# Splitting the units next to a norm into 384 + 384 columns in a two-layer transformer trunk

### Which function is being tuned?

```python
def rmsnorm(x, g):
    return x * lax.rsqrt(jnp.mean(x * x, axis=-1, keepdims=True) + EPS) * g
def modulate_in(x, g, shift, scale):
    return rmsnorm(x, g) * (1 + scale) + shift
def trunk_layer(xl, xc, ...):
    xl = xl + 0.5 * ml[2] * swiglu(modulate_in(xl, g[0], ml[0], ml[1]), f_in[0], f_out[0])
    xc = xc + 0.5 * mc[2] * swiglu(modulate_in(xc, g[0], mc[0], mc[1]), f_in[0], f_out[0])
    ol, oc = token_mixer(modulate_in(xl, g[1], ml[3], ml[4]), modulate_in(xc, g[1], mc[3], mc[4]), ...)
    xl = xl + ml[5] * ol
    xl = xl + 0.5 * ml[8] * swiglu(modulate_in(xl, g[2], ml[6], ml[7]), f_in[1], f_out[1])
    ...                                   # the context alike, in the first layer
# after both layers: rmsnorm(xl, g_final)
```

### What does the change do?

Halves of 768 tokens become columns 0 to 384 and 384 to 768. The second half then holds 128 latent and 256 context columns, so its affine step and its update are two instructions each (`by_kind`). In `after`, the second half's steps move to later chunks, the second sum moves from step 3 to step 6 of the first pair, and LAG becomes (7, 5); this also holds for norms of 512 tokens, whose columns stay 256 + 256. The first pair's results lie in the slots as 384 + 384 like other units, so `is_flat` goes. The last layer's first mixer pair, which needs 512 columns, is worked as 384 + 128.

```diff
-LAG = (4, 5)
+LAG = (7, 5)
 def halves(tokens):
-    return ((0, LAT, 0), (LAT, TOK, 1)) if tokens == TOK else ((0, LAT // 2, 0), (LAT // 2, LAT, 0))
+    return ((0, EVEN), (EVEN, TOK)) if tokens == TOK else ((0, LAT // 2), (LAT // 2, LAT))
+def by_kind(a, b):
+    return [(max(a, lo), min(b, hi), k) for k, (lo, hi) in enumerate(spans(TOK)) if max(a, lo) < min(b, hi)]
...
 # ScalarE, make_y
-    act.activation(buf[:, a:b], sq[m % 2][:, a:b], ACT.Identity,
-                   bias=mod_vec[:, k, shift + m:shift + m + 1],
-                   scale=scale1[:, k, m:m + 1]).then_inc(sems["affine"], 1)
+    for lo, hi, k in by_kind(a, b):
+        ins = act.activation(buf[:, lo:hi], sq[m % 2][:, lo:hi], ACT.Identity,
+                             bias=mod_vec[:, k, shift + m:shift + m + 1],
+                             scale=scale1[:, k, m:m + 1])
+    ins.then_inc(sems["affine"], 1)
 # ScalarE, down_last
 def after(m):
-    if m < 2:
-        second_square(m)
     if m == 2:
+        second_square(0)
+    if m == 5:
+        second_square(1)
         split_hi(p, i, 1, p.next_kc)
-    if m == 4:
+    if m == 7:
         root(p.tokens, 1)
 # VectorE, down_last (update() loops over by_kind)
 def after(m):
-    if m == 0:
+    if m == 2:
         second_update(0)
         split_lo(p, i, 0, p.next_kc)
-    if m == 1:
+    if m == 5:
         second_update(1)
-    if m == 2:
+    if m == 6:
         add_square(1)
-    if m == 3:
         split_lo(p, i, 1, p.next_kc)
-    if m == 6:
+    if m == 8:
         invert_root(p.tokens, 1)
 # TensorE, first pair after a norm
-parts = [h for h in halves(p.tokens) if h[1] <= tokens]
-for half, (a, b, _) in enumerate(parts):
+parts = [(a, min(b, tokens)) for a, b in halves(p.tokens)]
+for half, (a, b) in enumerate(parts):
     for step in range(LAG[half] + p.kc):
-        if half == 0 and step == 3 and pair0:
+        if half == 0 and step == 6 and pair0:
             norm_reduce(p.tokens, 1)
...
-                mm = product(s, k, p.kc, rhs_hi, rhs_lo, [(a, b, a)])
+                mm = product(s, k, p.kc, rhs_hi, rhs_lo, [(a, b, LAT * half if tokens == TOK else a)])
```

More of the change, by code:

```diff
@@ L365, in halves, with of_unit, like_unit @@
     def halves(tokens):
-        return ((0, LAT, 0), (LAT, TOK, 1)) if tokens == TOK else ((0, LAT // 2, 0), (LAT // 2, LAT, 0))
+        return ((0, EVEN), (EVEN, TOK)) if tokens == TOK else ((0, LAT // 2), (LAT // 2, LAT))
+    def by_kind(a, b):
+        return [(max(a, lo), min(b, hi), k) for k, (lo, hi) in enumerate(spans(TOK)) if max(a, lo) < min(b, hi)]
     def even_spans(tokens):
         return ((0, EVEN, 0), (EVEN, TOK, LAT)) if tokens == TOK else ((0, LAT, 0),)
-    def of_unit(s, tokens, flat):
-        if flat or tokens < TOK:
+    def of_unit(s, tokens):
+        if tokens < TOK:
             return slot[s][:, 0:tokens]
         return slot[s].rearrange("p (b c) -> p b c", b=2)[:, :, 0:EVEN]
[L380 to L386, removed]
+    def like_unit(tile, tokens):
+        return tile if tokens < TOK else tile.rearrange("p (b c) -> p b c", b=2)
     def kinds(tokens):
@@ L508, in _ @@
                         fetch(p, i, s)
-            for half, (a, b, _) in enumerate(halves(LAT)):
+            for half, (a, b) in enumerate(halves(LAT)):
                 sp.wait_ge(sems["final"], DC * (half + 1))
@@ L633, in normalize @@
             def normalize(tokens):
-                a, b, _ = halves(tokens)[1]
+                a, b = halves(tokens)[1]
                 norms[0] += 1
@@ L686, in root @@
             def root(tokens, half):
-                a, b, _ = halves(tokens)[half]
+                a, b = halves(tokens)[half]
                 t.wait("norm_sum")
@@ L695, in make_y @@
                 shift = mod_chunk(layer, 3 * norm)
-                for half, (a, b, k) in enumerate(halves(tokens)):
+                for half, (a, b) in enumerate(halves(tokens)):
                     for m in range(DC):
@@ L741, in body @@
                     act.wait_ge(sems["unit_done"], 2 * i + (p.first + 1))
-                    act.activation(like_unit(act_buf[:, 0:n], n, is_flat(p, i)), of_unit(0, n, is_flat(p, i)), ACT.Silu).then_inc(sems["slot_free0"], 1)
+                    act.activation(like_unit(act_buf[:, 0:n], n), of_unit(0, n), ACT.Silu).then_inc(sems["slot_free0"], 1)
                     split_hi(p, i, 0, ahead)
@@ L785, in down_last @@
                 i, s0 = p.pairs - 1, ssq_made[0]
-                (a0, b0, _), (a1, b1, _) = halves(p.tokens)
+                (a0, b0), (a1, b1) = halves(p.tokens)
                 for s in range(2):
@@ L822, in body @@
                         unit = z[:, bass.ds(2 * i + s, 1), 0:tokens].rearrange("p u t -> p (u t)")
-                        act.activation(like_unit(unit, tokens, is_flat(p, i)), of_unit(s, tokens, is_flat(p, i)), func).then_inc(sems[slot_free[s]], 1)
+                        act.activation(like_unit(unit, tokens), of_unit(s, tokens), func).then_inc(sems[slot_free[s]], 1)
                         split_hi(p, i, s, ahead)
@@ L1076, in make_y @@
             def make_y(tokens, after=None):
-                (a0, b0, _), (a1, b1, _) = halves(tokens)
+                (a0, b0), (a1, b1) = halves(tokens)
                 for m in range(DC + 1):
@@ L1121, in body @@
                         dve.wait_ge(sems["y_lo"], y_made[0])
-                    flat = is_flat(p, i)
-                    dve.tensor_tensor(like_unit(hid_buf[:, 0:n], n, flat), like_unit(act_buf[:, 0:n], n, flat), of_unit(1, n, flat),
+                    dve.tensor_tensor(like_unit(hid_buf[:, 0:n], n), like_unit(act_buf[:, 0:n], n), of_unit(1, n),
                                       ALU.mult).then_inc(sems["slot_free1"], 1)
@@ L1189, in update @@
                 def update(s, half):
-                    lo, hi, k = parts[half]
+                    a, b = parts[half]
                     m = 2 * i + s
-                    at = LAT * half
-                    return dve.scalar_tensor_tensor(x[:, m, lo:hi], slot[s][:, at:at + hi - lo], gates[:, k, m:m + 1], x[:, m, lo:hi],
-                                                    ALU.mult, ALU.add)
+                    for lo, hi, k in by_kind(a, b):
+                        at = LAT * half + lo - a
+                        ins = dve.scalar_tensor_tensor(x[:, m, lo:hi], slot[s][:, at:at + hi - lo], gates[:, k, m:m + 1], x[:, m, lo:hi],
+                                                       ALU.mult, ALU.add)
+                    return ins
                 def add_square(half):
-                    lo, hi, _ = parts[half]
+                    lo, hi = parts[half]
                     dve.wait_ge(sems["square"], q0 + 2 * i + 1 + 2 * half)
@@ L1546, in run_last @@
                 i = p.pairs - 1
-                (a0, c0, _), (a1, c1, _) = halves(p.tokens)
+                (a0, c0), (a1, c1) = halves(p.tokens)
                 for s in range(2):
```

### What does the profiler show before the change?

One profiled execution on the slowest core, in us unless ns is written; L12 is line 12 of the kernel. 1 busy time (PEld: TensorE's weight loads), 2 busy tenths in 40 slices (PEclk: granted clock), 3 DMA queues, 4 the chain that ended last, 5 costly groups with the idle time before them and its releaser, 6 DMA issues.

```text
span 2987.6 us, 40119 instructions
## 1 busy us (share of the span) xinstructions
PE 2813.4 (94%) x14866; PEld 2539.3 (85%) x14866; DVE 1714.7 (57%) x2888; ACT 853.4 (29%) x1145; POOL 290.7 (10%) x279
## 2 busy tenths in 40 slices
PE   6999999989987799999999899999997987899998
PEld 5999999979844589999999799999986944688887
DVE  7766667669636557766776772222247737633334
ACT  3221122241345442211222422112233256432222
POOL 0000000015322110000000100000004223000000
PEclk8999999999997899999999999999998998999999
DMA  5333233321211013333332232111212311123232
GB/s 205 103 130 131 94 133 125 122 72 56 60 32 46 29 43 124 115 133 107 119 133 107 78 112 72 63 57 63 73 54 86 81 27 41 57 91 104 87 103 80
DMA packets 63377, 264.97 MB, mean 89 GB/s; under 512 B 8881, under 2 KB 11825, under 8 KB 53681
## 3 DMA queue, kind: packets, MB, share of 16 engines
q1 hardware_dynamic: 50608, 180.17, 18.4%
q0 software_dynamic: 11520, 75.11, 7.7%
q10 hardware_dynamic: 1152, 8.39, 0.7%
HBM read 252.89 MB, written 2.10 MB: 85 GB/s over the span
## 4 chain that ended last, share of the span: by engine, by line
PE 83%; DVE 9%; ACT 4%; issue 2%; POOL 1%; DMA 1%; ACTq 0%; SPq 0%; DVEq 0%; POOLq 0%
PE ps L1525 75%; DVE conv_acc L1260 2%; PE ps L1716 1%; PE ps L1782 1%; POOL e_sb L631 1%; DVE w_lo L1008 1%; PE ps L1764 1%; DVE rstd L1061 1%; PE ps L1724 1%; DVE nmax L1366 1%; DMA x<-in_xT 1%; PE ps L1747 1%; DVE y_hi L1097 1%; DVE e_sb L1393 1%; DVE mod_start_acc L1458 1%
## 5 line engine op out<-in xcount | busy, mean ns | idle before, releaser
L1525 PE MATMUL ps<-y_hi,w_hi 128*128 128x384 f32 (+2 forms) x3184 | 906.8, 348 | 71.8 <-DVE w_lo L1008 34.3
L1525 PE MATMUL ps<-y_hi,w_lo 128*128 128x384 f32 (+2 forms) x3184 | 894.8, 344 | 0.0
L1525 PE MATMUL ps<-y_lo,w_hi 128*128 128x384 f32 (+2 forms) x3184 | 894.2, 344 | 0.0
L1525 PEld LDWEIGHTS ps<-y_hi,w_hi 128*128 128x128 f32 x3184 | 583.3, 190 | 114.3 <-issue 44.8
L678 ACT ACTIVATE w_hi<-w_raw 128x1024 fp32r<-128x1024 f32 (+1 forms) x290 | 326.6, 1128 | 1037.1 <-PE ps L1525 1037.1
L1525 PEld LDWEIGHTS ps<-y_lo,w_hi 128*128 128x128 f32 x3184 | 587.1, 190 | 22.3
L1525 PEld LDWEIGHTS ps<-y_hi,w_lo 128*128 128x128 f32 x3184 | 586.8, 190 | 21.0 <-issue 0.5
L1008 DVE TENSOR_TENSOR w_lo<-w_raw,w_hi 128x1024 fp32r<-128x1024 f32 (+1 forms) x290 | 386.2, 1332 | 304.1 <-ACT w_hi L678 300.8
L1023 DVE SCALAR_TENSOR_TENSOR mod_acc<-mod_raw,cact,mod_acc 128x256 f32<-128x256 f32 x896 | 360.1, 477 | 0.0
L1525 PE MATMUL ps<-h_hi,w_hi 128*128 128x384 f32 (+2 forms) x1254 | 354.0, 341 | 0.0
L1525 PE MATMUL ps<-h_hi,w_lo 128*128 128x384 f32 (+2 forms) x1254 | 351.4, 339 | 0.0
(11 more groups left out here) (171 smaller groups left out, 1970.9 us busy)
## 6 DMA issues: line engine op xcount, KB each, us to landing
w_raw<-in_w_up SPq DMA_DIRECT2D x176, 512.0 KB, 3.7
mod_raw<-in_w_mod POOLq DMA_DIRECT2D x64, 1024.0 KB, 5.1
w_raw<-in_w_down SPq DMA_DIRECT2D x64, 704.0 KB, 4.1
w_raw<-in_w_in SPq DMA_DIRECT2D x36, 512.0 KB, 3.6
mod_start<-in_w_mod ACTq DMA_DIRECT2D x8, 1024.0 KB, 22.1
w_raw<-in_w_out SPq DMA_DIRECT2D x16, 512.0 KB, 4.1
stack<-qk_hi SPq DMA_DIRECT2D x48, 96.0 KB, 2.1
band<-in_rpb POOLq DMA_DIRECT2D x16, 224.0 KB, 6.6
```

The source lines that it names most:

```text
L1525: mm = pe.matmul(slot[s][:, at:at + b - a], w[s][:, k, :], r[:, k, a:b], start=(opens and n == 0), stop=(closes and n == 2))
```

### What were the times without the change?

| what | us |
|---|---|
| time, median of 3 (lowest to highest) | 2988.89 (2987.81 to 2989.41) |
| profiled execution's own time | 2989.28 |
| its span in the trace | 2987.6 |
| TensorE matmuls busy | 2813.4 (94%) |
| VectorE busy | 1714.7 (57%) |
| ScalarE busy | 853.4 (29%) |
| GpSimd busy | 290.7 (10%) |
| TensorE waiting for y_lo of first halves (L1089), 30 waits | 29.1 |
| TensorE waiting for y_lo of second halves (L1099), 7 waits | 3.8 |

### Faster or slower?

Change in run time: +0.69%.

The kernel takes 3008.59 us after the change (3008.22 to 3008.88, 4 runs) against 2989.15 us before (2987.81 to 2991.14, 4 runs on the same chip): 19.4 us more, 0.65% by the medians; the ratio on record is 1.0069 (95% interval 1.0056 to 1.0082). The forecast was 3000 us, range 2980 to 3013.

A forecast was written before the change was run, and what follows sets the result against it. The prediction took the making of y, not TensorE's rate, to bound each norm. About 2 to 4 us more at four norms and 1.5 us at two others were summed to some 11 us, giving 3000 us, range 2980 to 3013.

The forecast's parts named there:

- TensorE's own columns: At the norms, TensorE's columns stay the same in sum, as 512 + 256 become 384 + 384.
- the making of y bounds each norm: At each norm TensorE is held by the making of y, not by its own rate.
- The earlier start: Second half's sums, root and inverse start about 3 us sooner; first cast only 0 to 2 us sooner.
- The longer inverse and the uncovered product and affine step behind it: After first-half chunks: second inverse 1.75 to about 2.5 us, product 0.95 to about 1.2; takes back most of the start.
- The wide half: Second half's eight chunks of y at 384 columns estimated at 12 us against 8.8 us, 3.2 us more.
- The rival way to a faster kernel: Second-half chunks stay near 1.1 us, 3 us earlier start kept at four norms: 2979 us; chance of faster 0.18.
- The four norms of 768 tokens: The 768-token norms behind the first were each to take about 2 to 4 us longer.
- The products behind the last chunk: At a norm's end, the six or so product triples behind the last chunk cost 1.5 us more.
- The first norm: The kernel's first norm was to take 1.5 us longer.
- The 512-token norm: Only the order changes at this norm, which was to take 1.5 us longer.

### Why was the prediction right in direction, and where its sizes fell short?

**The main cause.** The second half of y is made by GpSimd, ScalarE and VectorE together, and after the change it is 384 columns wide instead of 256. At the four norms of 768 tokens behind the first, eight chunks then take 12.3 to 12.6 us instead of 8.7 to 8.8, and TensorE ends behind the last of them. With the changed kernel left as it is, but that half of y made for only 256 columns at four norms, the eight chunks took 8.8 us and the kernel 2990.03 us: 18.6 us of the 19.4 us came back.

**TensorE's own columns.** The forecast held that 512 + 256 columns cost TensorE the same as 384 + 384, and that the making of y bounds each norm. Both hold. At full clock products of 512, 256 and 384 columns start 0.23, 0.12 and 0.17 us apart, so the two halves cost 0.35 us either way; and TensorE's waits for y in the first halves fell from 29.1 to 16.6 us, those in the second halves rose from 3.8 to 24.6 us. One norm differs: ahead of layer 2's mixer the first pair needs 512 columns only. Before, TensorE waited 7.1 us behind that pair for the next low weights; now it has 48 products more and waits for the second half's y within the pair.

**The earlier start.** It was to come about 3 us sooner and to be mostly gone by the first cast of the second half, 0 to 2 us sooner. At the norm ahead of layer 1's mixer it came 3.1 us sooner and 0.26 us were left; at the other three 1.9, 0.5 and 1.7 us. So the size was right, but the causes named were only in part. Of the 3.1 us, 2.8 were gone when the second inverse started, which now stands behind all eight chunks of the first half, as the forecast said. The longer inverse and the uncovered product and affine step behind it, which it named as well, took next to nothing: 4.8 us pass from that inverse's start to the first cast, and 4.7 passed before, when VectorE made the low parts of the first half's last two chunks meanwhile. Another cause was missed: ScalarE splits the next weights ahead of the first chunk and waits there for TensorE, whose second half now ends later, so VectorE stood idle 2.2 us ahead of the first y_lo. With that split put behind chunk 1 this fell to 0.9 us, and the first cast came 1.6 us sooner.

**The wide half.** The forecast 12 us for eight chunks was close to the 12.3 to 12.6 us measured. It was called an estimate and given no working, so that part is in some measure luck. What makes a chunk 1.67 us is mostly GpSimd's product of 1.35 us: a cast beside it takes 1.16 us and after it 0.36 us. With only the product cut to 256 columns a chunk took 1.40 us.

**The rival way to a faster kernel.** It wanted chunks to stay near 1.1 us whatever their columns. They took 1.67 us in the steady part, so it fell.

**What was mis-sized.** The sum was 11 us and the measured loss 19.4. The terms as written, four times 2 to 4 us and twice 1.5, add up to 11 to 19 us, 15 in the middle: the sum took the low end.

- The four norms of 768 tokens were put at 2 to 4 us each and took 5.4, 3.3, 4.0 and 3.4 us.
- The products behind the last chunk were put at 1.5 us more. At the norm ahead of layer 1's mixer they cost 2.1 us more: after TensorE's longer waits the granted clock fell from 1.00 to 0.50, and products started 0.32 us apart instead of 0.17. The forecast had taken the full clock throughout.
- The first norm was put at 1.5 us and took 3.7. With the new order alone it lost 0.8 us, with the new columns alone 3.1, so the wide half is most of it. The same code lost 2.2 to 3.2 us there in three other kernels, so part of the 3.7 varies from one execution to the next.
- The 512-token norm was put at 1.5 us and lost 2.3 from the order alone.

**The order.** The forecast had no separate price for it at the 768-token norms. With the new order and the old 512 + 256 columns the six norms lost 12.1 us, partly in TensorE's waits for low weights, which rose from 34.3 to 53.7 us in all; in the changed kernel they were 25.9 us. With the new columns and the old order they lost 17.8 us, and with both 22.0. So the columns are the larger cost, and the order does not bring back what they lose. With the new order and a second half of y made for 256 columns, the four later norms of 768 tokens together took 2.9 us less than before the change.

Left open: the two mixers together differed by up to 11 us between kernels whose mixers are the same, and the granted clock differed with them. What decides that was not tried, and how much of the loss at the norms the half clock makes was not measured apart from y.

### What carries over to other kernels?

When work is moved between two halves that different engines prepare, price the half's columns on the engine that prepares them, not on the one that consumes them: here 128 columns more cost TensorE 0.05 us a product at full clock (0.17 against 0.12 us), and GpSimd, ScalarE and VectorE together 0.46 us a chunk (12.41 against 8.77 us for eight). A half that is prepared last with nothing left to cover it was better the smaller one here. And a wait of the matmul engine can cost more than its length: behind the waits at one norm the granted clock fell, and the products after the last chunk took 2.1 us more.

### What did the runs show of the hardware that was not expected?

- The clock of TensorE fell at a norm where it had stayed at 1.00 before the change. It fell once in the first half (0.84 and 0.73 in two windows of 4 us), was back at 1.00, and fell again: a wait of 2.5 us and a stretch of 4 us with 6 products came ahead of that, and it then stood at 0.55 and 0.50 in the next two windows of 4 us while work went on with waits of 0.34 us. The Trainium skill, page "TensorE: Matmul & The Clock Gate", section "What's actually happening", states that the array runs at 1.2 or 2.4 GHz by its recent activity; spacings of 0.32 and 0.17 us for the same product agree with it.
- Layer 2's mixer took 10.5 us longer in the kernel with the new order and the old columns, whose code differs only at the norms; about half of it was lost in and behind a stretch of 15 us at 0.50, where the kernel before had 0.83. One of that kernel's four executions, 2999.94 us against 3009.52 to 3010.47, was some 10 us shorter; it has no trace, so that it lacked this loss is not shown. A loss of this size in the total need not be a loss of the stage that was changed, and only the trace by stretch tells them apart.
